# Later weight splits, natural slot order and grouped casts in a two-block mixer kernel

### What is the reference?

```python
# first block: the RWKV inputs, 1920 columns of the projection, on 512 tokens and 256 context tokens
u_rw, u_cv, u_ml, u_gate = jnp.split(h @ w_in[l], [OFF_CV, OFF_ML, OFF_GATE], axis=-1)
uc_rw = hc @ w_in[l, :, :OFF_CV]
ya, ya_c = _rwkv_mixer(u_rw, uc_rw, ...)

# second block, each of two layers
h = layer_norm(DEEPNORM_ALPHA * h + 0.5 * swiglu(h, ffa_w_in[i], ffa_w_out[i]), ln_g[i, 0], ln_b[i, 0])
h = layer_norm(DEEPNORM_ALPHA * h + hybrid_mixer(h, ...), ln_g[i, 1], ln_b[i, 1])

def hybrid_mixer(h, ...):
    proj = h @ w_in
    gq, gk, gv, gz, ga, gb, sq, sk, sv, mq, mkv = jnp.split(proj, IN_SPLITS, axis=-1)
    o_gdn = gated_deltanet(gq, gk, gv, gz, ga, gb, ...)     # chunks of 64 tokens, in order:
    #   v_new = u_n - w_n @ state; o_n = qd_n @ state + qk_n @ v_new
    #   state = state * gl_n + kd_n^T @ v_new
    o_sb = stick_breaking_attention(sq, sk, sv)
    o_mla = mla_attention(...)
    return jnp.concatenate([o_gdn, o_sb, o_mla], axis=-1) @ w_o
```

### What does the change do?

The change has five parts.

- In the RWKV input, ScalarE and VectorE no longer split three slabs at the stage's start (`ahead_of(3, past=True)`), and ScalarE takes the square roots of the key sums and the copy of the head table ("rw hb") at feature tile 10, no longer at 9.
- In the first feed-forward half of a layer of the second block, the slot is no longer set to 1 at the start of part 1, so slabs follow in their natural order.
- The slab after the delta rule gets a fence, so it is not split during the mixer's input projection. ScalarE splits it at turn (3, 0, 1) of the delta rule, in a new stream `act_recur`, and VectorE after the output of chunk 6, in `dve_recur`.
- In the attention stage, the casts of the first four tiles of the mixer's output for the projection (turns s0 to s3) become one turn at the end of the list, and the turns behind s0 move forward.
- `gd_take_turns` takes exactly one recurrence stream.

```diff
--- before.py
+++ after.py
@@ -1760,11 +1760,10 @@
 
 def act_rw_in(E, K):
     a, m = ScalarLine(E, "rw"), K.m
-    E.ahead_of(3, past=True)
     a.wait_ge(*K.at("rw ub"))
     later = []
     for f, g in fm_walk(E, 1920, lambda f: len(rw_segs(f))):
-        if (f, g) == (9, 0):
+        if (f, g) == (10, 0):
             a.wait_ge(*K.at("rw kk sums", 3))
             a.wait_ge(*K.at("rw hb"))
             for x, (c, n) in enumerate(zip(KK_COLUMNS, KK_WIDTHS)):
@@ -2870,9 +2868,6 @@
     Wi, Wo = K.I[wi][l], K.I[wo][l]
     for part, (first, nt) in enumerate(FF_PARTS):
         for f in range(nt):
-            if K.counting and (j, part, f) == (0, 1, 0):
-
-                K.next_slot = 1
             c = 128 * (first + f)
             i, wh, wl = t.weights([
                 (lambda x: view(x, [256, 8], [1, 128]), Wi[:, c:c + 128].rearrange("(k p) c -> p k c", p=128)),
@@ -3203,8 +3198,8 @@
 TURNS_BEFORE = (10, 1, 5, 1)
 
 
-def gd_take_turns(prep, *recur):
-    interleave(prep(0), prep(1), *recur, lag=4)
+def gd_take_turns(prep, recur):
+    interleave(prep(0), prep(1), recur, lag=4)
 
 
 def gd_cols(ti, p):
@@ -3414,6 +3409,13 @@
         yield
 
 
+def act_recur(E, K, l):
+    for turn in gd_chunks():
+        if turn == (3, 0, 1):
+            E.ahead_of()
+        yield
+
+
 def pool_recur(E, K, l):
     g, m = PoolLine(E, "gdr"), K.m
     g.wait_ge(*K.at("gd egl", l))
@@ -3464,6 +3466,8 @@
             else:
                 v.copy(y, K.bank("gd y2", l, c)[r, :])
             K.free(v, "gd y2", l, c)
+            if c == 6:
+                E.ahead_of()
         yield
 
 
@@ -3472,7 +3476,7 @@
 
 
 def act_gdn(E, K, l):
-    gd_take_turns(lambda n: act_prep(E, K, l, n))
+    gd_take_turns(lambda n: act_prep(E, K, l, n), act_recur(E, K, l))
 
 
 def dve_gdn(E, K, l):
@@ -3616,7 +3620,7 @@
 
 
 
-SB_TURNS = ("z0 z1 l0 l1 a0 b0 z2 o0 l2 a1 b1 z3 o1 l3 a2 b2 o2 a3 s0 b3 s1 o3 s2 T s3").split()
+SB_TURNS = ("z0 z1 l0 l1 a0 b0 z2 o0 l2 a1 b1 z3 o1 l3 a2 b2 o2 a3 b3 o3 T s").split()
 MLA_TURNS = ("h0 h1 h2 h3 v0 v2 " + " ".join(f"r{x}" for x in range(18)) + " T").split()
 
 
@@ -3671,7 +3675,7 @@
     if kind == "T":
         act_to_fm(a, K, ("sb T", l), 2, lambda f: m.catT[:, 4 + f, :])
     elif kind == "s":
-        act_split(a, K, ("cat", l), m.catT, m.hL, h + 1, h)
+        act_split(a, K, ("cat", l), m.catT, m.hL, 4)
     elif kind == "z":
         if h >= 2:
             a.wait_ge(*K.at("sb o", l, h - 2))
@@ -3714,7 +3718,7 @@
         v.copy(m.osb[:, :, 64 * h:64 * h + 64], view(K.bank("sb o", l, h), [64, 4], [1, 64]), ("sb out", l, h))
         K.free(v, "sb o", l, h)
     elif kind == "s":
-        dve_split(v, K, ("cat", l), m.catT, m.hL, h + 1, h)
+        dve_split(v, K, ("cat", l), m.catT, m.hL, 4)
 
 
 
@@ -3974,6 +3978,7 @@
         E.come(f"delta rule {l}, ring lent")
         if K.counting:
             K.next_slot = NSLOT - 1
+        K.fences[E.slab] = f"delta rule {l}, ring lent"
         K.fences[E.slab + 1] = K.late[E.slab + 1] = f"delta rule done {l}"
         pe_gdn(E, K, l)
         E.come(f"delta rule done {l}")
```

### What does the profiler show before the change?

The page is one execution under the profiler, slowest core; times in us unless marked ns, Lnnn a source line. Parts: engine busy times, 40 slices in busy tenths (PEclk is TensorE's granted clock), DMA queues, the critical chain, the costliest instruction groups (busy, mean ns, idle before and its releaser), DMA issues.

```text
span 4169.0 us, 71022 instructions
## 1 busy us (share of the span) xinstructions
PE 3951.3 (95%) x30810; PEld 3175.7 (76%) x30810; DVE 2107.0 (51%) x2948; ACT 1314.9 (32%) x1896; POOL 142.3 (3%) x190
## 2 busy tenths in 40 slices
PE   8998978999999999999989999999999989999998
PEld 5756867887777888888777688887888767688886
DVE  4966566755444445334645453345333746553335
ACT  4243233323323223222323432223222332532222
POOL 0000011220000000000000000000000000000000
PEclk9998978999999999999999899999999999999999
DMA  7213000014332233333102033322333201023331
GB/s 250 71 41 111 11 2 3 3 66 142 121 131 97 91 101 91 101 97 96 52 3 90 1 106 93 100 96 86 101 91 111 62 2 61 31 86 102 91 101 51
DMA packets 319751, 327.94 MB, mean 79 GB/s; under 512 B 10064, under 2 KB 243552, under 8 KB 318032
## 3 DMA queue, kind: packets, MB, share of 16 engines
q1 hardware_dynamic: 312144, 287.01, 22.3%
q0 software_dynamic: 7296, 36.40, 2.4%
HBM read 314.99 MB, written 8.39 MB: 78 GB/s over the span
## 4 chain that ended last, share of the span: by engine, by line
PE 74%; issue 12%; DVE 8%; ACT 4%; DMA 1%; POOL 0%; DVEq 0%; ACTq 0%; SPq 0%; POOLq 0%
PE psum L246 72%; PE psum L253 2%; DVE arena L300 1%; ACT ring L350 1%; DVE arena L311 1%; ACT arena L350 1%; DVE ring L331 1%; DVE r L300 1%; DVE ring L300 1%; ACT r L350 1%; DVE arena L331 1%; DMA ring<-in_w_ada 0%; DMA ring<-in_w_in 0%; DVE ring L307 0%; DVE arena L315 0%
## 5 line engine op out<-in xcount | busy, mean ns | idle before, releaser
L246 PE MATMUL psum<-r 128*128 128x512 f32 (+2 forms) x12960 | 2891.6, 384 | 26.1 <-DVE r L300 24.2
L246 PEld LDWEIGHTS psum<-r 128*128 128x128 f32 x12960 | 2343.2, 188 | 560.9 <-DVE r L300 28.4
L300 DVE TENSOR_TENSOR r<-ring,r 128x2048 fp32r<-128x2048 f32 (+2 forms) x261 | 573.7, 2198 | 333.2 <-ACT r L350 329.4
L350 ACT ACTIVATE arena<-psum 128x512 f32<-128x512 f32 (+7 forms) x516 | 272.8, 529 | 1066.5 <-PE psum L246 983.5
L350 ACT ACTIVATE r<-ring 128x2048 fp32r<-128x2048 f32 (+2 forms) x261 | 478.5, 1833 | 369.8 <-PE psum L246 321.9
L246 PE MATMUL psum<-arena 64*64 64x64 f32 (+10 forms) x5918 | 496.0, 270 | 48.8 <-DVE arena L300 19.4
L246 PEld LDWEIGHTS psum<-arena 64*64 64x64 f32 (+5 forms) x5918 | 324.3, 154 | 198.0 <-issue 115.3
L300 DVE TENSOR_TENSOR arena<-arena,psum 128x512 f32<-128x512 f32 (+4 forms) x233 | 138.8, 596 | 592.0 <-PE psum L246 572.5
L246 PE MATMUL psum<-ring 64*64 64x64 f32 (+3 forms) x7792 | 307.9, 234 | 46.4 <-ACT ring L350 12.8
L311 DVE SCALAR_TENSOR_TENSOR arena<-arena 128x512 f32<-128x512 f32 (+3 forms) x322 | 271.1, 842 | 109.5 <-ACT arena L350 98.4
L246 PEld LDWEIGHTS psum<-ring 64*64 64x64 f32 (+2 forms) x7792 | 263.0, 144 | 69.5 <-issue 36.1
(11 more groups left out here) (95 smaller groups left out, 1332.9 us busy)
## 6 DMA issues: line engine op xcount, KB each, us to landing
ring<-in_ffa_w_in SPq DMA_DIRECT2D x88, 512.0 KB, 5.2
ring<-in_ffb_w_in SPq DMA_DIRECT2D x88, 512.0 KB, 5.1
ring<-in_w_mlp SPq DMA_DIRECT2D x32, 1024.0 KB, 5.4
ring<-in_w_in SPq DMA_DIRECT2D x31, 1024.0 KB, 5.4
ring<-in_w_ada SPq DMA_DIRECT2D x24, 1024.0 KB, 5.2
ring<-in_mix_w_in SPq DMA_DIRECT2D x24, 1024.0 KB, 5.2
ring<-in_ffa_w_out SPq DMA_DIRECT2D x20, 1024.0 KB, 5.0
ring<-in_ffb_w_out SPq DMA_DIRECT2D x20, 1024.0 KB, 5.0
```

The lines of the kernel that those rows point to most:

```text
L246: ins = self.raw.matmul(o, l, r, start=start, stop=stop, skip_group_check=True)
L300: self.done(self.raw and self.raw.tensor_tensor(o, a, b, f), keys)
L350: self.done(self.raw and self.raw.activation(o, i, f, scale=scale, bias=bias), keys)
```

### What were the times without the change?

| what | value |
|---|---|
| median of 3 runs | 4170.77 us (4170.29 to 4179.77) |
| profiled execution, its own time | 4170.77 us |
| its span in the trace | 4169.0 us |
| TensorE matmul (PE) busy | 3951.3 us, 95% |
| VectorE (DVE) busy | 2107.0 us, 51% |
| ScalarE (ACT) busy | 1314.9 us, 32% |
| GpSimd (POOL) busy | 142.3 us, 3% |
| mean granted TensorE clock | 0.967 of full speed |
| chain that ended last | PE 74%, issue 12%, DVE 8%, ACT 4%, DMA 1% |

### What was expected?

TensorE was taken to bound the kernel, so only splits or copies on its path count: 5.1 + 4.1 + 4.6 + 0.5 = 14.3 us over 4170.8, or 4185 us, between 4175 and 4191.

### What happened to the run time?

The kernel now needs 0.87% more time.

| | before | changed |
|---|---|---|
| median | 4170.53 us (4168.73 to 4179.77, 4 runs) | 4208.04 us (4203.21 to 4215.56, 4 runs) |
| ratio to before, 95% interval | | 1.0087 [1.0066, 1.0108] |
| profiled execution, its span | 4170.77, 4169.0 us | 4198.86, 4197.1 us |
| mean granted TensorE clock | 0.967 | 0.966 |
| PE busy | 3951.3 us | 3955.7 us |

The change made the kernel slower by 37.5 us. The profiled execution of the changed kernel is the quickest of its executions, 28 us over the profiled one of before; its counters show the same work, so what grew is waiting and TensorE's own pace.

What follows compares the result with a forecast made beforehand.

Steps and rivals of the forecast that it cites:

- The third slab of the RWKV input is split late: RWKV input, feature tile 4: TensorE waits for copy, shift and VectorE's split in turn, +5.1 us.
- The bank of the head table is freed late: RWKV input, tile 10: its PSUM bank is freed at 468.4 us, TensorE wants it at 464.3, +4.1 us.
- VectorE's split inside the delta rule: Delta rule, between chunks 6 and 7: the split delays the last 16 products, +2.3 us in each of two layers, 4.6.
- The slot order costs nothing: Slab order: costs and gives nothing, as a slab's turn is longer than load and split.
- The grouped casts cost 0.5 us: Attention's last turns: about 2.6 us each of ScalarE and VectorE work moves, +0.5 us in all, up to 2 either way.

### Why was the prediction right on two parts and wrong on the sum?

The direction was right and the time was not: 4185 us was forecast with 4175 to 4191 as its range, and the kernel took 4208.04 us, 37.5 more than before, and 4204.68 in a second measurement, 33.4 more.

**The main cause of the measured slowdown**, and of its being so much more than forecast, is the place of the four grouped casts in the attention stage: about 15 us of the 32 that the traces show for the whole change. The rest is the RWKV input's 9 and the delta rule's 8. (Alone in the kernel before, the times put it at 11 us and the RWKV part at 12; what sets it apart is that the sum had 0.5 us for it.) The new list `SB_TURNS` has 22 turns beside the 25 of `MLA_TURNS`, so its end isn't the end of the stage: the casts (2.61 us on ScalarE, 3.08 us on VectorE) came to stand, in each engine's program, between the second-last and the last block of the latent attention's softmax. VectorE took the maximum of the last scores 4.37 us after TensorE started the row that completes them, where before it took 0.43 us; TensorE waited 4.60 us in place of 1.15 for the exponential, and the output projection behind it started at a mean granted clock of 0.75 in place of 1.00. Moving only these casts three turns later in the changed kernel took it from 4204.7 to 4183.3 us, 21 us of a loss of 33; in the kernel before, the attention part alone (casts grouped, products moved forward) cost 11 us (0.16 to 0.37%), and the same grouped casts at the last turn cost nothing that the times show (4170.8 against 4171.5 us). By the traces the part is 7.6 us a layer, 15 in all; the times of 11 and 21 us lie on both sides of that, and I can't say whether the difference between them is more than the measurement's own spread.

The Trainium skill, "PSUM — Partial Sum Buffer", section "Engine vs sequencer instructions", says that the queues of ScalarE and VectorE are strict first in, first out; this trace agrees, as VectorE began its ready maximum only at 3699.13 us, behind casts that it had begun at 3696.14.

**The third slab of the RWKV input is split late: the wait is right.** The prediction said that TensorE would wait 5.1 us for copy, shift and split in turn. It waited 4.99 us.

**The bank of the head table is freed late: the wait is right.** The prediction counted the rotation of five PSUM banks, found that tile 10 needs that bank, and said 4.1 us. TensorE waited 3.86 us for ScalarE. What it left out, at both waits of the RWKV input, are the slower matmuls behind them. The 96 products behind the first took 18.38 us, and 19.34 in another trace, where they took about 16.5 before; the 24 behind the second took 7.34 and 8.39, where those of tile 9 took 5.75. So at the end of tile 10 TensorE was 12.4 to 14.3 us late by the traces, for 9.2 forecast. About 4 us of that seem to come back in the scan, as the stage to the merge is 8.7 us longer on average; the traces overlap there, so this is not shown. With the RWKV part alone (late split, square roots and table copy at tile 10) the kernel took 12 us more (0.20 to 0.40%).

**VectorE's split inside the delta rule: right in kind, somewhat small.** The prediction said 2.3 us in each of two layers. The wait grew by 2.83 - 0.70 = 2.13 us, and then the next slab ran at a granted clock of 0.86, where before it was 1.00. The slower slab took up a gap of 1.43 us that TensorE had before at the following slab, which was split by the time it got there. With the slot order and this part alone the kernel took 0 to 11 us more, 5 by the ratio; 4.6 us were forecast, and the traces show 8.4, with passes that overlap.

**The slot order costs nothing: not contradicted, and not tested by itself.** TensorE waits nowhere between that part of the first feed-forward half and the mixer's first load, in either layer, in the trace before or after. The step was run only together with the delta rule part.

**The grouped casts cost 0.5 us: wrong, and this is the step that broke the sum.** The prediction weighed how much work was moved ("about 2.6 us of ScalarE and as much of VectorE within the attention's last turns") and took the same work at another place for the same cost. It did not follow the order of one engine's program: in the last turns the chain is scores, maximum, exponential, transposes, and the stick-breaking products that might have covered a delay were themselves moved in front of it (no run shows whether they would have). Before, two of these casts stood one at a time ahead of the last maximum and two behind it, each 0.69 us on VectorE, and TensorE's waits there stayed at 0.56 and 1.15 us. In place of the 0.5 us for both layers, with up to 2 either way, the traces show 15.2, and the times 11 and 21.

**A term left out: what TensorE's clock does after a wait.** The forecast priced each wait by its length. In this kernel each of the new waits of 3 to 5 us was followed by a stretch of slower matmuls: a mean granted clock of 0.81 and 0.79 for the 8 us behind the RWKV input's waits of 4.99 and 3.86 us, 0.86 for the 12.6 us behind a wait of 2.83 us, 0.75 for the 8 us behind waits of 4.60 and 0.38 us. The same stretches before had 1.00, behind no wait, a wait of 0.70, and waits of 1.15 and 0.38 us. In the projection that is 29 matmuls for 36 in 8 us, or 7 x 8/36 = 1.6 us a layer by estimate. With the 5.6 us up to the projection's first product that makes 7.2, beside the 7.6 a layer from the load times. The two levels that such a mean mixes are 1.2 and 2.4 GHz. The Trainium skill, "TensorE: Matmul & The Clock Gate", section "What's actually happening", puts it as "the default state is throttled, and activity releases the throttle"; the projection agrees, with 0.75 for the 8 us behind the wait and 1.00 for the next 12, in which TensorE was busy all the time.

**What stays open.** In the trace after, layer 0 from the mixer's first load to the rotary columns is 10.5 us longer than in the trace before (303.9 for 293.4 us), and with the slot order and the delta rule part alone it is 303.6. The longer wait for the split is 2.1 us of that. In both traces TensorE ran at a mean granted clock of 0.59 for 15 us ahead of the delta rule (2080 to 2095 us and 2074 to 2089), where the same work before had 0.77 (2077 to 2092); the 64 products there took 24.9 us after and 21.6 before, 3.3 us more. This can come without the part: with only the RWKV part the clock was 0.58 there (2085.5 to 2100.5) and the pass took 300.6 us, while two further traces with the delta rule part took 298.5 and 300.0. With the part in place the passes are 4.2 us longer on average, of which the end of the delta rule accounts for about 2.1. I take the rest for the clock's chance, but no run shows why it fell there, nor that the part has no hand in it.

### What carries over to other kernels?

Work that is moved within an engine's program has to be priced by what it now stands in front of, not by its length: write down the chain of the last block in a stage and see whether the moved operations come between two of its steps. Where two lists of turns run side by side, the end of the shorter one is not the end of the stage. Small casts that are needed only by the next stage can go behind the last step of the chain, where here they cost nothing that the times show, or one by one between blocks. On a kernel that is bound by TensorE, add to each new wait of some microseconds the slower matmuls behind it, here 1.6 to 2.8 us behind each of the RWKV input's two waits.

### What did the runs show of the hardware?

How much a wait of a few microseconds costs afterwards was not in my sum: 2.83 us of waiting, in place of 0.70, was followed by 12.6 us at a mean granted clock of 0.86. One kernel's executions spread by 0.4% (4159.64 to 4177.12 us for the kernel before on one chip), and the traces of one kernel differ in where the granted clock fell (two of the changed kernel have layer 0's mixer up to the rotary columns at 303.9 and 298.5 us), so a difference of 0.1%, like that of the slot order and the delta rule part alone (0.00 to 0.26%), hardly stands clear of it.
